# A buffer of its own for the gated unit's head 2, and a new order of v's loop, mixing, first S5 quarter and gates

**Profiler page.** One profiled execution on the slowest core, in us unless ns is written; L12 is line 12 of the kernel. 1 busy time (PEld: TensorE's weight loads), 2 busy tenths in 40 slices (PEclk: granted clock), 3 DMA queues, 4 the chain that ended last, 5 costly groups with the idle time before them and its releaser, 6 DMA issues.

```text
span 1022.4 us, 17351 instructions; the slowest of 8 cores (1016.1 to 1022.4 us)
## 1 busy us (share of the span) xinstructions
PE 943.4 (92%) x5426; PEld 488.0 (48%) x5426; DVE 658.1 (64%) x1080; ACT 320.3 (31%) x480; POOL 111.7 (11%) x192
## 2 busy tenths in 40 slices
PE   2998687988699999899999999999999999999996
PEld 0455344655345444644444444444444444775444
DVE  8577766865355656645773595854677874764567
ACT  4547446565332212334100243000332001453100
POOL 2025500000200020000100020200110200100003
PEclk9999879999799999999999999999999999999998
DMA  9995576004699998187353367143484233476302
GB/s 147 183 159 68 77 112 118 14 17 93 111 147 121 210 119 109 32 258 246 104 165 108 109 204 268 65 124 93 142 285 153 83 125 93 146 231 213 103 1 85
DMA packets 59373, 133.92 MB, mean 131 GB/s; under 512 B 8211, under 2 KB 17683, under 8 KB 57558
## 3 DMA queue, kind: packets, MB, share of 16 engines
q1 hardware_dynamic: 50982, 95.91, 29.4%
q0 software_dynamic: 8304, 36.91, 26.1%
HBM read 156.73 MB, written 27.64 MB: 180 GB/s over the span
## 4 chain that ended last, share of the span: by engine, by line
PE 81%; DVE 8%; issue 3%; DMA 3%; ACT 2%; POOL 2%; SPq 1%; DVEq 0%; POOLq 0%; ACTq 0%
PE psa L1630 53%; PE psb L1630 26%; DMA Wu<-w_in 2%; DVE strm L656 1%; DVE lst L672 1%; PE psa L1937 1%; SPq L411 1%; DMA ring<-sc_w_up 1%; DVE k L647 1%; ACT CAp L1385 1%; DVE strm L647 1%; DVE merged L656 1%; DVE yT L656 1%; DVE vb L647 0%; ACT LT L1385 0%
## 5 line engine op out<-in xcount | busy, mean ns | idle before, releaser
L1630 PE MATMUL psa<-x1T,ring 128*128 128x512 bf16 (+1 forms) x1280 | 227.6, 338 | 2.1 <-DMA ring<-sc_w_up 0.7
L1630 PE MATMUL psb<-ring,hid 128*128 128x512 bf16 x896 | 201.8, 379 | 0.0
L1630 PEld LDWEIGHTS psa<-x1T,ring 128*128 128x128 bf16 x1280 | 121.6, 98 | 107.8 <-issue 7.9
L647 DVE TENSOR_TENSOR hid<-rl 128x512 bf16<-128x512 f32 (+1 forms) x160 | 93.9, 587 | 82.3 <-ACT rl L1388 79.6
L1388 ACT ACTIVATE rl<-psa,cst 128x512 f32<-128x512 f32 (+1 forms) x160 | 96.8, 605 | 136.7 <-PE psa L1630 115.0
L1630 PEld LDWEIGHTS psb<-ring,hid 128*128 128x128 bf16 x896 | 86.5, 98 | 104.1 <-issue 2.8
L1388 ACT ACTIVATE pgt<-pgt 128x512 f32<-128x512 f32 (+1 forms) x34 | 21.4, 629 | 269.2 <-DVE pgt L647 269.2
L1388 ACT ACTIVATE sig<-psa,bhalf 128x512 f32<-128x512 f32 (+1 forms) x100 | 60.4, 604 | 136.6 <-PE psa L1630 124.8
L1630 PE MATMUL psa<-xJ,Wga 128*128 128x512 bf16 (+1 forms) x320 | 63.7, 343 | 2.0 <-DVE yT L656 2.0
L1630 PE MATMUL psa<-xJ,Wgb 128*128 128x512 bf16 (+1 forms) x320 | 62.9, 341 | 0.0
L1630 PE MATMUL psa<-Wpg,x1T 128*128 128x512 bf16 (+1 forms) x272 | 62.5, 379 | 0.0
(11 more groups left out here) (217 smaller groups left out, 1175.4 us busy)
## 6 DMA issues: line engine op xcount, KB each, us to landing
ring<-sc_w_up SPq DMA_DIRECT2D x128, 256.0 KB, 4.4
ring<-sc_w_down SPq DMA_DIRECT2D x112, 256.0 KB, 3.9
sc_w_up<-w_up POOLq DMA_DIRECT2D x8, 1024.0 KB, 10.8
sc_w_down<-w_down POOLq DMA_DIRECT2D x16, 512.0 KB, 25.1
strm<-x_tok SPq DMA_DIRECT2D x16, 512.0 KB, 7.4
o_y<-strm SPq DMA_DIRECT2D x15, 512.0 KB, 5.9
wlast<-sc_w_down SPq DMA_DIRECT2D x16, 256.0 KB, 5.3
xJ<-xT POOLq DMA_DIRECT2D x3, 1024.0 KB, 26.5
```

What stands on the lines that cost most here:

```text
L647: did(v.tensor_tensor(out=out, in0=a, in1=b, op=op).then_inc(dve_done, 1))
L1630: return t.matmul(out, lhsT=lhsT, rhs=rhs, start=start, stop=stop, **kw)
```

**Old kernel.**

| | before |
|---|---|
| median of 3 runs | 1023.64 us |
| profiled execution | 1023.89 us, span of the slowest core 1022.4 us |
| TensorE busy | 943.4 us (92%) |
| VectorE busy | 658.1 us (64%) |
| ScalarE busy | 320.3 us (31%) |
| GpSimd busy | 111.7 us (11%) |
| TensorE's share of the chain that ended last | 81% |

**Reference program.**

```python
z = x @ w_in + b_in
u_a, z_b, gate_a, gate_b = jnp.split(z, [512, 1536, 2560], axis=-1)
y_a, hT_re, hT_im = s5_mixer(u_a, ...)        # scan over positions, GELU, y * sigmoid(y @ w_glu + b_glu)
u_b, v_b = jnp.split(jax.nn.gelu(z_b), 2, axis=-1)
v_b = layer_norm(v_b, sgu_ln_g, sgu_ln_b)
y_b = u_b * spatial_mix(v_b, sgu_w, sgu_b)    # per 128 positions: (tril(W_s[h]) v) + b[h], 4 heads
merged = (jax.nn.sigmoid(gate_a) * (y_a @ w_branch_a)
          + jax.nn.sigmoid(gate_b) * (y_b @ w_branch_b))
mix = merged @ w_out + b_out
x1 = layer_norm(DN_ALPHA * x + mix, ln1_g, ln1_b)
ff = jnp.square(jax.nn.relu(x1 @ w_up + b_up)) @ w_down + b_down
ple = jax.nn.sigmoid(x1 @ w_ple_gate + b_ple_gate) * (p @ w_ple)
x2 = layer_norm(DN_ALPHA * x1 + ff + ple, ln2_g, ln2_b)
```

**Patch.** Head 2 gets a buffer of its own, `ub2`, where `Wu` was; head 3 still uses head 0's. The first gate weight `Wgb0` moves to the home of `ub1`, so that its load waits for the mixing of head 1, and a cast of `w_up` is issued ahead of it; before, it was loaded ahead of v's loop. `Wpg` and `Wout` are cut in halves with homes of their own. All of the S5 constants (the powers `W` to the last) are made before v's loop, and `CA` of the second quarter in it rather than in the gates; the first two turns of `LT` go among the steps ahead of v's loop. TensorE takes head 2, the first mixings, the first S5 quarter, head 3 and the last mixing in the new order; the tables for S5's other quarters in the gate steps are new, with the last `y` at step 17 rather than behind step 19. The same products are computed, each in the same shape.

```diff
-TURN_AT = {1: [0], 2: [1], 4: [2], 5: [3], 10: [4], 12: [5], 14: [6], 16: [7]}
-CHUNK_AT = {3: [0], 4: [1], 5: [2], 6: [3], 12: [4], 14: [5], 16: [6]}
-G_CHUNK = {5: [8], 6: [9], 7: [10, 11], 13: [12], 14: [13], 15: [14, 15]}
-G_TURN = {2: [8], 3: [9], 5: [10], 6: [11], 11: [12], 12: [13], 13: [14], 14: [15]}
-G_WITHIN = {5: [4, 5], 6: [6, 7], 13: [8, 9], 14: [10, 11], 18: [12, 13, 14, 15]}
-G_Y = {8: [4, 5], 9: [6, 7], 15: [8, 9, 10, 11]}
-G_SAMPLE = {9: 1, 15: 2}
-G_WIDEN_B = {0: (2, 0), 1: (2, 1), 9: (3, 0), 10: (3, 1)}
-G_WIDEN_C = {4: 1, 12: 2, 17: 3}
-
-USE4 = [("LTo", q) for q in range(8)] + [("ub", 2, 1), ("ub", 2, 3), ("ub", 3, 0), ("ub", 3, 2), ("ub", 3, 4), ("T", 1), ("T", 3), ("Y", 1), ("Y", 3), ("LTo", 8), ("LTo", 9),
-        ("LTo", 10), ("T", 5), ("LTo", 11), ("T", 7), ("Y", 5), ("Y", 7), ("LTo", 12), ("LTo", 13), ("LTo", 14), ("T", 9), ("LTo", 15),
-        ("T", 11), ("Y", 9), ("Y", 11), ("T", 13), ("T", 15), ("Y", 13), ("Y", 15)]
-USE7 = [("us",), ("ub", 2, 0), ("ub", 2, 2), ("ub", 2, 4), ("ub", 3, 1), ("ub", 3, 3)] + [x for qt in range(4) for x in (("T", 4 * qt), ("T", 4 * qt + 2), ("Y", 4 * qt), ("Y", 4 * qt + 2), ("Ys", qt))]
+TURN_AT = {1: [2], 2: [3], 6: [4], 7: [5], 9: [6], 11: [7]}
+CHUNK_AT = {1: [0], 2: [1], 3: [2], 4: [3], 8: [4], 9: [5], 11: [6], 13: [7]}
+
+G_CHUNK = {2: [8], 3: [9], 4: [10, 11], 9: [12], 10: [13], 11: [14, 15]}
+G_TURN = {0: [8], 1: [9], 2: [10], 3: [11], 7: [12], 8: [13], 9: [14], 10: [15]}
+G_WITHIN = {2: [4, 5], 3: [6, 7], 9: [8, 9], 10: [10, 11], 15: [12, 13, 14, 15]}
+G_Y = {5: [4, 5, 6, 7], 11: [8, 9, 10, 11], 17: [12, 13, 14, 15]}
+G_SAMPLE = {5: 1, 11: 2, 17: 3}
+G_WIDEN_B = {5: (3, 0), 6: (3, 1)}
+G_WIDEN_C = {7: (2, 0), 8: (2, 1), 12: (3, 0), 13: (3, 1)}
+
+USE4 = [("LTo", q) for q in range(8)] + [("ub", 2, 1), ("ub", 2, 3), ("T", 1), ("T", 3), ("Y", 1), ("Y", 3), ("ub", 3, 0), ("ub", 3, 2), ("ub", 3, 4)]
+USE4 += [("LTo", 8), ("LTo", 9), ("LTo", 10), ("T", 5), ("LTo", 11), ("T", 7), ("Y", 5), ("Y", 7), ("LTo", 12), ("LTo", 13), ("LTo", 14),
+         ("T", 9), ("LTo", 15), ("T", 11), ("Y", 9), ("Y", 11), ("T", 13), ("T", 15), ("Y", 13), ("Y", 15)]
+USE7 = [("us",), ("ub", 2, 0), ("ub", 2, 2), ("ub", 2, 4), ("T", 0), ("T", 2), ("Y", 0), ("Y", 2), ("Ys", 0), ("ub", 3, 1), ("ub", 3, 3)]
+USE7 += [x for qt in range(1, 4) for x in (("T", 4 * qt), ("T", 4 * qt + 2), ("Y", 4 * qt), ("Y", 4 * qt + 2), ("Ys", qt))]
 
...
-    Wgb = [sb("Wgb0", GO + 8192, [128, 8, 512], BF16)]
-    Wpg = sb("Wpg", GO, [128, 8, 1024], BF16)
-    IO = GO + 16384
+    IO = GO + 16448
...
-    ub = [sb(f"ub{i}", DO + 8256 * i, [128, TT]) for i in range(2)]
+    ub = [sb("ub0", DO, [128, TT]), sb("ub1", DO + 8256, [128, TT]), sb("ub2", GO + 8192, [128, TT])]
+    ub.append(ub[0])
+    Wgb = [sb("Wgb0", DO + 8256, [128, 8, 512], BF16)]
+    Wpg = [sb("Wpg0", GO, [128, 4, 1024], BF16), sb("Wpg1", DO + 8256, [128, 4, 1024], BF16)]
...
-    Wout = sb("Wout", DO, [128, 8, 1024], BF16)
+    Wout = [sb("Wout0", GO + 8192, [128, 4, 1024], BF16), sb("Wout1", DO, [128, 4, 1024], BF16)]
...
-    mgB = [sb(f"mgB{m}", DO + 8256 * m if m < 3 else RO - 64, [128, TT]) for m in range(NEARLY)]
+    mgB = [sb(f"mgB{m}", (GO + 8192, DO, DO + 16512, RO - 64)[m], [128, TT]) for m in range(NEARLY)]
...
-            g.wait_ge(pe_done, at("pe", "us"))
-            g.wait_ge(pe_done, at("pe", "u", 3, 3))
-            load(Wgb[0], "w_in", 2560, ld_wgb[0])
-
...
             load(Wpb, "w_pb", 0, ld_wpb)
-            for i in range(3, 8):
+            cast("w_up", 3, 4, cast_up)
+            g.wait_ge(dve_done, at("dve", "mix", 1, 1))
+            load(Wgb[0], "w_in", 2560, ld_wgb[0])
+            for i in range(4, 8):
                 g.wait_ge(cast_up, 16 * i)
                 cast("w_up", i, i + 1, cast_up)
...
-            s5b = itertools.chain(sums(), scan(0), make_CA(0), make_LT(2))
-            s5c = itertools.chain(make_CA(1), scan(1), make_LT(3), make_CA(2))
-            s5_more = {8: scan(2), 13: make_CA(3), 16: scan(3)}
+            s5b = itertools.chain(make_CA(0), sums(), scan(0), make_LT(2), make_CA(1))
+            s5c = itertools.chain(scan(1), make_LT(3), make_CA(2))
+            s5_more = {6: scan(2), 9: make_CA(3), 12: scan(3)}
...
             now[0] = "main"
-            for _ in itertools.islice(s5, 5 + 2 + 5 + 1 + 20):
+            for _ in s5:
                 pass
             now[0] = "side"
-            s5b = itertools.chain(s5, s5b)
             for n in range(17):
                 v_stats(n)
-                tick(s5b, 750)
+                tick(s5b, 1000 if n < 14 else 0)
                 v_aggr(n)
-                tick(s5b, 750)
-                if n == 11:
+                tick(s5b, 1000 if n < 14 else 0)
+                if n == 10:
                     mix_sample(0)
             join()
-            tick(s5b, 2048)
+            tick(s5b, 2600)
             for h in range(2):
                 mix(h, 0)
                 mix(h, 1)
             v_sample()
-            join()
-            tick(s5b, 1024)
             mix(2, 0)
             mix(2, 1)
+            join()
             tick(s5b, 1024)
             mix(3, 0)
...
-                if h >= 2:
-                    s.wait_ge(dve_done, at("dve", "mixs", h - 2))
-                    s.wait_ge(dve_done, at("dve", "mix", h - 2, 1))
-                func(ub[h % 2][:, t0:t0 + n], PS[bank][:, 0:n], AF.Gelu_apprx_tanh, bias=c_["b_in"][:, 4 + h:5 + h])
+                if h == 3:
+                    s.wait_ge(dve_done, at("dve", "mixs", 0))
+                    s.wait_ge(dve_done, at("dve", "mix", 0, 1))
+                func(ub[h][:, t0:t0 + n], PS[bank][:, 0:n], AF.Gelu_apprx_tanh, bias=c_["b_in"][:, 4 + h:5 + h])
...
+                elif i in (14, 17):
+                    lt_out(i // 17)
...
-                if n in (7, 8):
-                    widen_B(1, (n - 7,))
-                if n == 15:
+                if n in (3, 4):
+                    widen_B(1, (n - 3,))
+                elif n in (8, 10):
+                    widen_C(0, (n // 10,))
+                elif n == 14:
                     rho_out(1)
+            u_gate(2, 0, 7)
             v_norm(15)
+            u_gate(2, 1, 4)
             v_norm(16)
+            for u in range(2, 5):
+                u_gate(2, u, 4 if u % 2 else 7)
             diag(0)
             diag(1)
-            for u in range(5):
-                u_gate(2, u, 4 if u % 2 else 7)
-                if u == 0:
-                    widen_C(0, (0,))
-            for u in range(5):
-                u_gate(3, u, 7 if u % 2 else 4)
-                if u == 0:
-                    widen_C(0, (1,))
+            widen_B(2, (0,))
             for q in range(4):
                 t_out(q)
             for q in range(4):
                 y_out(q)
             ys_out(0)
+            widen_B(2, (1,))
+            for u in range(5):
+                u_gate(3, u, 7 if u % 2 else 4)
+                if u == 0:
+                    widen_C(1, (0,))
+            widen_C(1, (1,))
...
+                if i in (13, 16):
+                    lt_turn(i // 16)
...
-            t.wait_ge(dve_done, at("dve", "sgs"))
-            chunk_in(7)
+            def heads(h, *units):
+
+                for u in units:
+                    bank = 4 if (u + h) % 2 else 7
+                    if (h, u) == (2, 0):
+                        t.wait_ge(dve_done, at("dve", "sgs"))
+                    else:
+                        freed(USE4 if bank == 4 else USE7, "ub", h, u)
+                    u_gate(h, u, bank)
+
+            def mix_behind(h, half):
+
+                t.wait_ge(dve_done, at("dve", "mix", h - 1, half))
+                mix(h, half)
+
             t.wait_ge(ld_wub2, 16)
-            for h in (2, 3):
-                for u in range(5):
-                    bank = 4 if (u + h) % 2 else 7
-                    freed(USE4 if bank == 4 else USE7, "ub", h, u)
-                    u_gate(h, u, bank)
-                    if (h, u) == (2, 1):
-                        t.wait_ge(act_done, at("act", "vnorm", 16))
-                        mix(0, 0)
-                        mix(0, 1)
-                    if u in (2, 3) and h == 2 or u in (3, 4) and h == 3:
-                        m, half = (1, u - 2) if h == 2 else (3, u - 3)
-                        t.wait_ge(dve_done, at("dve", "mix", m - 1, half))
-                        mix(m, half)
-                if h == 2:
-                    t.wait_ge(dve_done, at("dve", "mix", 1, 0))
-                    mix(2, 0)
-                    t.wait_ge(dve_done, at("dve", "mix", 1, 1))
-                    mix(2, 1)
-            for q in range(4):
-                within(q)
-            for q in range(4):
+            heads(2, 0, 1, 2)
+            t.wait_ge(act_done, at("act", "vnorm", 16))
+            mix(0, 0)
+            mix(0, 1)
+            heads(2, 3, 4)
+            within(0)
+            within(1)
+            mix_behind(1, 0)
+            within(2)
+            within(3)
+            y_in(0)
```

(63 more changed lines are left out.)

**After the run.** Change in run time: -2.3%.

The kernel takes 1000.28 us, the median of 4 runs; the kernel before took 1023.93 us beside it. The ratio is 0.9768, with a 95% interval of 0.9751 to 0.9785: 23.7 us less. The span of the slowest core went from 1022.4 to 997.8 us.

A forecast was written before the change was run, and what follows sets the result against it. TensorE was taken to bound the span, but to wait for others where the change acts. The sum was 1023.6 - 13 - 10 - 2 + 4 = about 1003 us, 8 times in 10 between 992 and 1015.

The forecast's parts named there:

- The stretch from head 2 to the first gate step: From the end of v's loop to the first gate step: 33 to 35 us instead of 47.4, minus 13 us.
- the 6.0 us wait for the shared buffer: TensorE's wait for head 2's buffer, before the gates: head 2's own buffer removes all 6.0 us.
- the 4.5 us wait for the last turn: TensorE's wait for the last turn of LT, before the gates: the earlier turn removes most of 4.5 us.
- the better clock: Between v's loop and the first gate step: a granted clock better than 0.82, with no size given.
- VectorE's chain of mixings: Behind v's last norm: eight half mixings, some 21 us, stay; TensorE can fill them with S5's first quarter and head 3.
- the S5 constants made ahead of v's loop: Ahead of v's loop: the last doubling of W delays VectorE's first statistics, plus 2 us.
- The gate steps: The 20 gate steps: about 88 us instead of 97.9, minus 10 us.
- its first reason: In the gate steps: CA of the second quarter is already made and scans come earlier, for minus 10 us.
- The return of the last y: Behind the gate steps: the last y leaves before two gate steps, hiding about 2 of 7.7 us of DMA wait.
- The late load of the first gate weight: At the first gate: Wgb0, loaded after about 131 us in 16.6 us, lands about when gates want to start; plus 2 us.

**Why the prediction was right, and where its steps were not.**

Forecast were 1003 us (992 to 1015) and a faster kernel; 1000.28 us were measured, 23.7 us less than before. The main cause of the outcome has two halves of nearly the same size, and a run shows each: head 2's own buffer, and the new tables of the gate steps. With the new kernel kept and the old wait of head 2 on head 0's mixing put back (and the few steps moved that this wait forces), it is 12 us slower (ratio to before 0.9887 against 0.9768); with the old tables of the gate steps put back, it is 13 us slower (0.9895). Together that is 25 us, about the 23.7 us of the whole change. The first half needs the new order of mixing and S5's first quarter: with the new homes and the buffer alone, in the old order, the kernel is only 8 us faster than before (0.9922).

**The stretch from head 2 to the first gate step.** The forecast took 13 us off a stretch of 47.4 us, by removing the 6.0 us wait for the shared buffer and most of the 4.5 us wait for the last turn, at a better clock. Over the same stretch 36.0 us were measured on the slowest core (112.0 to 148.0 us) where 33 to 35 were expected. From head 2 on it fell by the medians from 42.7 to 31.4 us, 11.3 us less; on the slowest cores the gain is 4.9 us of idle time and 6.5 us of the same matmuls at a granted clock of 0.98 in place of 0.82. The forecast named the better clock but gave it no size. That VectorE's chain of mixings stays and that TensorE has to fill it with S5's first quarter and head 3 was right: with the buffer alone, in the old order, the stretch was 36.7 us, and four waits of 5.2 us in all for VectorE's mixings stood in place of the 6.0 us. The chain was sized too short: some 21 us behind v's last norm were estimated, and the eight half mixings ended 28.8 us behind it (121.7 to 150.5 us on the slowest core), as VectorE also waited for TensorE (2.6 and 1.8 us) and had the samples to do (1.5 us). TensorE still waits 2.9 us for the seventh.

**The last turn and v's loop.** Here the forecast failed on the larger term. It had most of the 4.5 us wait for the last turn won, and 2 us lost to the S5 constants made ahead of v's loop. The wait did go, but TensorE's waits for `vg` in v's loop rose from 0.5 to 6.2 us, and head 2 starts at the same time as before (116.2 and 116.1 us on the slowest cores): v's loop starts 0.7 us later and is 1.3 us shorter by the medians. The 1.3 us are not the removed wait either. With the new homes and the buffer in the old order, the wait for the last turn was still there (4.5 us) and v's loop took 51.8 us, as short as the 52.0 us of the kernel after. So on balance the new order of the loop, the removed wait included, won nothing, where the forecast had up to 2.5 us won. VectorE now takes its first statistics at 68.9 us in place of 65.8 us and does up to 2000 columns of S5 work for each tile of v in place of 1500; with `CA` of the second quarter taken out of the loop again, v's loop was 0.6 us shorter under otherwise equal orders, so the new waits are in the main not that one piece. Which of the rest makes them was not tried.

**The gate steps.** The forecast of 10 us less was met (95.7 to 85.5 us), but its first reason failed, so that the size came out right is in part luck. It said that they shorten as `CA` of the second quarter is already made and the scans come earlier. With the old tables and `CA` made in v's loop they took 95.5 us, and 96.3 us with it back among them: VectorE's relief is worth nothing by itself, and its earlier scans alone were not tried. The order is what counts. The forecast named one wait there, of 2.8 us for `CAp`; the trace of before has two, of 5.9 us, and three for `mgB`, VectorE's merged gates, of 5.7 us, which it left out. The old tables gave TensorE little but gates in the first steps, while VectorE put up to 3000 columns of S5 work between two of its `mgB`; TensorE waited 4.3 to 6.0 us for `mgB` there in the kernel with the old tables, by core. With half as many columns allowed in the first five steps, and nothing else changed, the waits fell to 0.23 us and the gate steps from 95.5 to 90.3 us. The new tables fill these steps with turns, chunks and kernels of S5, and TensorE waits 1.5 us for `mgB`; the wide copies of `CAp` come in halves at two steps, after which TensorE waits 0.32 us for them instead of 3.1 and 2.8 us. That the copies in halves alone do this was not tried.

**The return of the last y.** Forecast: 2 of the 7.7 us hidden by two gate steps. Measured: 2.7 us less from the last gate step to the GLU (10.6 to 7.9 us), and back to 10.6 us when the last quarter's kernels and y were put at their old steps. That kernel is 5 us slower in all; 1.3 us of it are in the gate steps.

**The late load of the first gate weight.** The forecast put 2 us on it: issued at about 131 us, landed 16.6 us later. On the slowest core it was issued at 136.5 us and landed after 10.4 us, at 146.9 us. So the landing was forecast within 1 us by two errors that cancel: the mixing ahead of it was later, and the 16.6 us lie between two loads of the kernel before, the one of this weight, which took 10.3 us there too, and a slower one of the other gate weight. VectorE's half mixing that the first gate also waits for ended at 147.4 us. On two of the eight cores the load came last and TensorE waited 4.1 and 3.0 us, where the others waited 2.6 to 2.9 us for VectorE. So the term is between 0 and 1.5 us, but the load has hardly any slack: in the kernel with the last quarter at its old steps, where nothing ahead of the load is changed, TensorE waited for it on five of eight cores, up to 4.3 us.

**What the forecast added up.** The first gate was to start 9 us earlier (13, less 2 for v's loop and 2 for the load); it starts 11.2 us earlier by the medians. Nearly all of that is in the stretch behind head 2's start: up to there nothing was won, against up to 2.5 us forecast, and the load cost less than its 2 us. The gate steps (10.2 us for 10) and y's return (2.7 us for 2) were met within 1 us. So the sum of 1003 us lies within 3 us of the measured time, but in part by luck: the buffer and y's return were right in kind, while what the last turn didn't give was made up elsewhere, and the gate steps gave their 10 us for another reason than `CA`.

**What to carry to other kernels.**

Where two engines share a row of steps, give each step about as much work on either: TensorE waited 4.3 to 6.0 us because VectorE's side work was put between steps that held little of TensorE's, and halving that side work there, with the total unchanged, took 5 us off the gate steps. A second buffer pays in full only if the engine that it frees has something to do at that place (6.0 us off the stretch in the old order, 9.9 us in the new), so change the order with it. And count a wait that is removed from a loop's end as won only after asking what the loop itself waits for: here 4.5 us went at the end, 5.7 us came inside the loop, and the loop was no shorter than with the wait.

**What the runs showed of the hardware.**

An idle stretch of TensorE cost more than its length here, as the granted clock was low behind it. Engine busy times by window, before, around the 6.0 us wait:

```profile
core 1: us, PE busy (x) PEld busy (x) DVE busy (x) ACT busy (x) POOL busy (x), PEclk, DMA share, GB/s
116.00:122.00 6.00, 6.00 (x20) 2.26 (x19) 1.84 (x3) 2.88 (x5) 4.82 (x9) 0.58 0.00 0
122.00:129.00 7.00, 1.04 (x17) 0.86 (x15) 5.04 (x4) 0.94 (x3) 0.02 (x1) 0.92 1.31 190
129.00:133.00 4.00, 3.96 (x14) 1.78 (x15) 0.00 (x0) 2.55 (x3) 0.00 (x0) 0.50 0.45 61
```

Right behind the wait the clock is 0.50 of full, that is 1.2 of 2.4 GHz, and eight matmuls of 512 columns take 3.57 us where they take 1.9 us at full clock (3.3 to 3.6 us on the eight cores). With the old wait put back into the new kernel the clock behind it is 0.50 again (129.2 to 133 us). It is also low behind the 4.5 us wait for the last turn (0.58 from 116 to 122 us). In the kernel after, the same stretch has no wait over 1 us before its end and stands at 0.98; behind the 2.9 us wait at its end the clock is low once more (0.68 from 147.9 to 153 us). The Trainium skill, "TensorE: Matmul & The Clock Gate", Part 1: The HAM clock gate, says that "the default state is throttled, and activity releases the throttle"; this case's 0.50 behind the wait agrees. In the stretch of the mixings the clock gave back about as much as the idle time did: 6.5 and 4.9 us on the slowest cores, 6.1 and 5.4 us by the medians of eight.
